# Moving the transposes of the next expert's rows into the middle of the gate/up product

### What does this kernel compute?

```python
hg = jnp.einsum('td,edf->tef', xb, w_gate_e)      # 1024 -> 256, 64 experts
hu = jnp.einsum('td,edf->tef', xb, w_up_e)
hid = jax.nn.silu(hg) * hu * combine[..., None].astype(xb.dtype)
routed = jnp.einsum('tef,efd->td', hid, w_down_e) # 256 -> 1024
...
out = routed + (jax.nn.silu(xb @ w_gate_s) * (xb @ w_up_s)) @ w_down_s
```

### What does the change do?

The eight transposes of the next expert's rows move from behind the gate/up products to between their two halves, with two buffers each of `xgT_h` and `xgT_l`. ScalarE makes `xgT_h` ahead of the SiLU, and VectorE makes `xgT_l` ahead of `hid`. The second pair of parts takes the place of the third buffer of down weights; the load of down weights e is issued when the down product of e-2 is done, and stands behind the load of gate/up of e+2 in SyncE's order.

```diff
-        xgT_h = sb("xgT_h", [P, NK, P], F32R, 24 * KB)
-        xgT_l = sb("xgT_l", [P, NK, P], F32R, 28 * KB)
...
-        dn = [sb(f"dn{b}", [P, 2, D], F32, at) for b, at in enumerate((0, 8 * KB, spot2[0]))]
+        dn = [sb(f"dn{b}", [P, 2, D], F32, 8 * KB * b) for b in range(2)]
+        at_xgt = (24 * KB, spot2[0])
+        xgT_h = [sb(f"xgT_h{n}", [P, NK, P], F32R, at) for n, at in enumerate(at_xgt)]
+        xgT_l = [sb(f"xgT_l{n}", [P, NK, P], F32R, at + 4 * KB) for n, at in enumerate(at_xgt)]
...
                 gu_load(2, 2)
-                dn_load(2, 2)
...
                 def next_dn(e, s):
-                    wait_in_loop(dn_done, ps_no * NEXP + e - 2)
-                    dn_load(e, s % 3)
+                    wait_in_loop(dn_done, ps_no * NEXP + e - 1)
+                    dn_load(e, s % 2)
...
                     for s in range(4, 10):
                         next_gu(6 * i + s, s)
-                        next_dn(6 * i + s - 1, s - 1)
+                        next_dn(6 * i + s - 2, s - 2)
+                next_dn(NEXP - 2, NEXP - 2)
                 next_dn(NEXP - 1, NEXP - 1)
...
                     if s < NEXP - 1:
                         high(u + 1, s + 1, i)
+                    xgt_hi((s + 1) % 2, T0 + u + 2)
                     act.wait_ge(gu_done, E0 + u + 1)
                     nc.scalar.activation(sg[:, :], ps[:, 2, 0:DE], ACT.Silu).then_inc(silu_ready, 1)
-                    xgt_hi(T0 + u + 2)
...
                         low(u + 1, s + 1)
+                    xgt_lo((s + 1) % 2, T0 + u + 2)
                     dve.wait_ge(gu_done, E0 + u + 1)
...
                     STT(hid[:, :], ps[:, 2, DE:2 * DE], cw[s % 6][:, :], sg[:, :], ALU.mult, ALU.mult).then_inc(hid_ready, 1)
-                    xgt_lo(T0 + u + 2)
...
                     for n in range(2):
                         pe.wait_ge(gu_low, 2 * (E0 + u) + n + 1)
                         for k in range(n * HK, (n + 1) * HK):
-                            ins = product(both, ((xgT_h[:, k, :], xgT_l[:, k, :]),
+                            ins = product(both, ((xgT_h[s % 2][:, k, :], xgT_l[s % 2][:, k, :]),
                                                  (gu_h[s % 2][:, :, k, :], gu_l[s % 3][:, :, k, :])), k, 0, k == 0, k == NK - 1)
+                        if n == 0:
+                            transposes((s + 1) % 2, R0 + 16 * (among(s + 1, i, 2) + 1))
                     ins.then_inc(gu_done, 1)
-                    transposes((s + 1) % 2, R0 + 16 * (among(s + 1, i, 2) + 1))
```

More of the change, by code:

```diff
@@ L391, in build @@
         gu_landed = [sem(f"gu_landed{b}") for b in range(3)]
-        dn_landed = [sem(f"dn_landed{b}") for b in range(3)]
+        dn_landed = [sem(f"dn_landed{b}") for b in range(2)]
         gu_high = sem("gu_high")
@@ L947, in _, with xgt_hi @@
             gate_sigmoid(0)
-            def xgt_hi(count):
+            def xgt_hi(n, count):
                 act.wait_ge(xgt_done, count)
-                nc.scalar.activation(xgT_h[:, :, :], ps[:, 0:2, :].rearrange("p b (k s) -> p (b k) s", k=HK),
+                nc.scalar.activation(xgT_h[n][:, :, :], ps[:, 0:2, :].rearrange("p b (k s) -> p (b k) s", k=HK),
                                      ACT.Copy).then_inc(xgt_high, 1)
@@ L990, in experts_of_pass @@
                 high(0, 0, 0)
-                xgt_hi(T0 + 1)
+                xgt_hi(0, T0 + 1)
                 experts_in_order(act, expert)
@@ L1411, in rows_of, with xgt_lo @@
                                         ALU.add).then_inc(rows_listed, 1)
-            def xgt_lo(count):
+            def xgt_lo(n, count):
                 dve.wait_ge(xgt_high, count)
-                TT(xgT_l[:, :, :], ps[:, 0:2, :].rearrange("p b (k s) -> p (b k) s", k=HK), xgT_h[:, :, :].bitcast(F32),
+                TT(xgT_l[n][:, :, :], ps[:, 0:2, :].rearrange("p b (k s) -> p (b k) s", k=HK), xgT_h[n][:, :, :].bitcast(F32),
                    ALU.subtract).then_inc(xgt_low, 1)
@@ L1456, in experts_of_pass @@
                 low(0, 0)
-                xgt_lo(T0 + 1)
+                xgt_lo(0, T0 + 1)
                 S0 = ps_no * (16 * NEXP // 2)
@@ L1870, in down @@
                     pe.wait_ge(hidt_ready, E0 + v + 1)
-                    pe.wait_ge(dn_landed[s % 3], ps_no * (16 * turns(s % 3, 3)) + 16 * (among(s, i, 3) + 1))
+                    pe.wait_ge(dn_landed[s % 2], ps_no * (16 * turns(s % 2, 2)) + 16 * (among(s, i, 2) + 1))
                     wait_any(pe, y_ready_x, E0 + v)
@@ L1874, in down @@
                         for k in range(2):
-                            ins = mm(aux[:, 2 + c, :], hidT[:, k, :], dn[s % 3][:, k, c * W:(c + 1) * W], start=(k == 0),
+                            ins = mm(aux[:, 2 + c, :], hidT[:, k, :], dn[s % 2][:, k, c * W:(c + 1) * W], start=(k == 0),
                                      stop=(k == 1))
```

### What did one profiled run look like?

The page is one execution under the profiler, slowest core; times in us unless marked ns, Lnnn a source line. Parts: engine busy times, 40 slices in busy tenths (PEclk is TensorE's granted clock), DMA queues, the critical chain, the costliest instruction groups (busy, mean ns, idle before and its releaser), DMA issues.

```text
span 1409.2 us, 17153 instructions
## 1 busy us (share of the span) xinstructions
PE 1311.8 (93%) x5869; PEld 1000.3 (71%) x5869; DVE 822.2 (58%) x1283; ACT 631.4 (45%) x654; POOL 198.4 (14%) x196
## 2 busy tenths in 40 slices
PE   6999999999999989969999999999999999998971
PEld 5887777778788877856767777776676676675760
DVE  3324353433343456577776767667767667664498
ACT  3321341531334224235656566565566565564221
POOL 2000002000000003321222121121121121121100
PEclk9999999999999999989999999999999999999986
DMA  6321211112332523538999999999998999994961
GB/s 227 103 90 60 89 60 60 60 60 93 117 104 94 169 90 120 224 138 323 362 362 360 350 361 350 354 349 350 344 339 327 356 340 351 356 342 152 363 252 60
DMA packets 82409, 319.18 MB, mean 226 GB/s; under 512 B 16232, under 2 KB 19904, under 8 KB 57408
## 3 DMA queue, kind: packets, MB, share of 16 engines
q1 hardware_dynamic: 57728, 273.69, 53.0%
q0 software_dynamic: 18784, 33.63, 6.5%
q10 hardware_dynamic: 5856, 11.34, 2.3%
HBM read 314.40 MB, written 38.80 MB: 251 GB/s over the span
## 4 chain that ended last, share of the span: by engine, by line
PE 75%; DVE 10%; DMA 9%; issue 3%; ACT 2%; SPq 0%; DVEq 0%; ACTq 0%
PE ps L1580 19%; PE ps L1582 18%; PE ps L1581 18%; PE aux L1875 11%; DMA gu<-in_w_up_e 9%; PE ps L1846 3%; DVE yt L1506 2%; ACT gu_h L965 1%; PE ps L1766 1%; DVE state L1137 1%; PE aux L1898 1%; DVE xgT_l L1415 1%; DVE gu_l L1449 1%; PE aux L1660 1%; DVE xres L1429 1%
## 5 line engine op out<-in xcount | busy, mean ns | idle before, releaser
L1449 DVE TENSOR_TENSOR gu_l<-gu,gu_h 128x2048 fp32r<-128x2048 f32 x128 | 288.2, 2291 | 169.9 <-ACT gu_h L965 169.9
L965 ACT ACTIVATE gu_h<-gu 128x2048 fp32r<-128x2048 f32 x128 | 238.1, 1912 | 47.6 <-DMA gu<-in_w_up_e 47.3
L1875 PE MATMUL aux<-dn,hidT 128*128 128x512 f32 x512 | 235.4, 603 | 1.2 <-ACT hidT L985 1.2
L1580 PE MATMUL ps<-gu_h,xgT_h 128*128 128x512 f32 x512 | 207.3, 405 | 18.9 <-DVE xgT_l L1415 16.6
L1035 DVE TENSOR_TENSOR w_l<-raw,w_h 128x2048 fp32r<-128x2048 f32 x41 | 94.0, 2292 | 197.9 <-ACT w_h L724 197.8
L1582 PE MATMUL ps<-gu_h,xgT_l 128*128 128x512 f32 x512 | 201.7, 394 | 0.0
L1581 PE MATMUL ps<-gu_l,xgT_h 128*128 128x512 f32 x512 | 200.9, 392 | 0.0
L724 ACT ACTIVATE w_h<-raw 128x2048 fp32r<-128x2048 f32 x48 | 91.7, 1916 | 192.5 <-PE ps L1582 185.5
L1875 PEld LDWEIGHTS aux<-dn,hidT 128*128 128x128 f32 x512 | 92.1, 190 | 93.2 <-issue 91.8
L971 ACT ACTIVATE y_sb<-aux 128x1024 f32<-128x1024 f32 x64 | 65.6, 1026 | 168.9 <-PE aux L1875 168.9
L687 POOL DMA_INDIRECT y_rows<-y_sb,ixs x64 | 65.9, 1030 | 511.1 <-ACT y_sb L971 371.3
(11 more groups left out here) (315 smaller groups left out, 2000.3 us busy)
## 6 DMA issues: line engine op xcount, KB each, us to landing
gu<-in_w_gate_e SPq DMA_DIRECT2D x64, 1024.0 KB, 7.0
gu<-in_w_up_e SPq DMA_DIRECT2D x64, 1024.0 KB, 16.4
dn<-in_w_down_e SPq DMA_DIRECT2D x64, 1024.0 KB, 15.9
raw<-in_w_in SPq DMA_DIRECT2D x28, 1024.0 KB, 5.1
yt<-y_rows SPq DMA_DIRECT2D x3, 4096.0 KB, 16.2
raw<-in_w_pa SPq DMA_DIRECT2D x4, 1024.0 KB, 5.0
raw<-in_w_pb SPq DMA_DIRECT2D x4, 1024.0 KB, 5.1
raw<-in_w_out SPq DMA_DIRECT2D x4, 1024.0 KB, 4.9
```

The lines of the kernel that those rows point to most:

```text
L965: nc.scalar.activation(gu_h[s % 2][:, :, at, :], gu[s % 3][:, :, at, :], ACT.Copy).then_inc(gu_high, 1)
L1449: TT(gu_l[s % 3][:, :, at, :], gu[s % 3][:, :, at, :], gu_h[s % 2][:, :, at, :].bitcast(F32), ALU.subtract).then_inc(gu_low, 1)
L1580: mm(bank, a_h, b_h, start=first, stop=False)
L1875: ins = mm(aux[:, 2 + c, :], hidT[:, k, :], dn[s % 3][:, k, c * W:(c + 1) * W], start=(k == 0), stop=(k == 1))
```

### What were the times without the change?

| what | value |
|---|---|
| time, median of 3 runs | 1408.54 us (1403.79 to 1409.64) |
| the profiled execution: its time, its span | 1410.96 us, 1409.2 us |
| TensorE busy | 1311.8 us, 93% |
| VectorE busy | 822.2 us, 58% |
| ScalarE busy | 631.4 us, 45% |
| granted TensorE clock, mean | 0.967 of full speed |
| one `xgT_l` subtraction on VectorE | 1211 ns, 65 of them |
| one `xgT_h` copy on ScalarE | 1022 ns, 65 of them |
| one half of `gu_l` on VectorE | 2291 ns, 128 of them |
| down weights, issue to landing | 15.9 us median |
| chain that ended last | TensorE 75%, VectorE 10%, DMA 9% |

### Did it help?

Slower: a run takes 0.54% more time than it did.

The changed kernel took 1414.69 us (median of 20 runs, 1408.77 to 1424.02) against 1408.82 us before (20 runs, 1397.81 to 1412.4): ratio 1.0054, 95% interval 1.0037 to 1.0071 (the ratio is the estimate that goes with the interval; the two medians alone give 1.0042). The medians lie 5.9 us apart. The profiled execution took 1410.29 us, at the low end of its runs; its span is 1408.7 us, with TensorE busy 1304.8 us.

The account below looks back on a forecast made before the run. The prediction took TensorE and the DMA engines both to be near their limit. It summed 1408.5 us before, + 37 for costs and - 7 for the saved wait, to about 1438 us, range 1397 to 1482.

Parts of the forecast that it names:

- Bound by TensorE, with the DMA engines close behind: Between about 650 and 1300 us TensorE is never idle for long, one expert every 10.2 us, with DMA engines 95% busy.
- The gather as the price: Gathered rows, issued behind the scatter, land after the earlier transposes want them; TensorE stands 1.5 us in mid product.
- Its size: Landing shortens one us per us of period; period settles near 11.0 us against some 10.4 before, +35 us.
- What was saved: TensorE's wait for `xgT_l`, 6.9 us in 16 waits, can come off its path.
- Two buffers of down weights just enough: Down weights' load is issued where it was but needed one expert sooner, some 17 us later, just enough.
- a gate/up buffer freed later: Smaller cost: within the expert the gate/up buffer is freed about 1 us later.
- `hid` behind `xgT_l`: Smaller cost on VectorE: `hid` stands behind `xgT_l` (1.2 us), and TensorE needs `hid` before the next products.
- The way to the other side: Landing shortens once the DMA queue is less full, no stall stays: about 1396 us; faster by over 0.5% given 0.18.

### Why was the prediction right in direction and wrong in size?

**The cause.** The change made the kernel 5.9 us slower because it moved the transposes of the gathered rows 2.7 us earlier in the expert while the gather stayed where it was, behind the scatter. The rows are then late in 26 of 62 experts, and TensorE stands 0.7 us in the mean and 1.7 at most in mid product, 18.6 us in all. That wait took the place of another: before, TensorE lost 14.0 us to gate/up weights that landed too late. With both waits gone (gather issued ahead of the scatter, and one early wait for a scatter in every sixth expert relaxed) the changed kernel takes 1394.7 us and the kernel before 1394.6 us with the same edits, where the unedited kernel before took 1405.3 us beside them: the rest of the change makes no difference that these runs can tell.

**Bound by TensorE, with the DMA engines close behind: right.** The intervals of experts without a stall are 10.213 us (kernel before) and 10.265 us (changed kernel) with gather ahead of scatter and the wait relaxed, and the DMA engines' landing times decide what is lost above that.

**The gather as the price: right.** The prediction had the rows landing 1.5 us after TensorE wants them, 11.3 us after an issue that can't be earlier. They have 9.9 us, and the waits for `xg` appear in the profile after and not in the one before. With the transposes put back by about 2 us alone, the wait fell from 21.4 to 1.2 us (26 to 3 times, as the weight loads of the transposes show it) and the time to 1.0004 of the kernel before.

**Its size: the step that failed.** The prediction let the landing shorten by one microsecond for each microsecond of longer period, so that the period settled near 11.0 us, +35 us. Measured, the stalls for rows were 18.6 us. The mean interval (the first left out) rose from 10.44 to 10.57 us, and the median landing fell from 11.2 to 9.8 us: about eleven for one. The landing time was not one number that shifts a little. After a stall the next gathers landed fast, and at full pace they slowed again: from 800 us on, one after 11.2 us (a stall), then 7.3, 6.4, 9.7 and 10.7 us (the next stall). So most experts ran at full pace, and 26 of 62 paid. The likely reason lies in the weights' queue. In the kernel before it fell behind at full pace, from 10.2 us of landing in the first 100 us of the experts to 17 us in the last 300; after, with the stalls, it stayed at 9.4 us. That a stall lets the DMA engines catch up is argued from this, as no run varied the stall alone. The fixed 11.3 us, taken from a stretch at full pace, was no property of the gather.

**What was saved: under-counted, and misread.** The prediction set only the 6.9 us of waits for `xgT_l` against the cost. They were a part of the stalls that the new one replaced, 14.0 us, with the late weights behind them (47.3 us of ScalarE's waiting in 34 cases): VectorE splits the next weights ahead of `xgT_l`. With the transposes left in their old place and the weights on time (the kernel before, gather ahead of scatter, wait relaxed) no wait for `xgT_l` was left in the long stretch from 680 to 1280 us. There was nothing there for the move itself to win. What it did win is in the first interval, which went from 13.8 to 10.4 us, as TensorE no longer stood 1.74 us for the parts of expert 1 and went on at a granted clock of 1.00 instead of 0.50.

**Two buffers of down weights just enough: right.** The kernel before with this half of the change alone took 1408.3 us (1.0002 of the time without), with no wait for them. The small cost that the prediction set on a gate/up buffer freed later didn't show either: no wait for these weights is left in the changed kernel.

**`hid` behind `xgT_l`: right as a risk, idle here.** It shows only where VectorE is late: with the transposes behind the seventh block instead of the fourth, the weight loads of the transposes of `hid` waited 21.2 us for it, these transposes 2.5 us. A cost that the prediction did not have is 0.9 us in expert 0, where neither transposes nor a down product now cover the making of `hid`. Another is 0.05 us in each expert, 3.2 us in all: products cut in two blocks run 5.68 us in place of 5.56, and 0.07 us of it comes back between them and the down product.

**The way to the other side** was that the landing shortens and the period holds its pace to the end, at 1396 us. The changed kernel with the gather ahead of the scatter and the relaxed wait held its pace to the end, at 1394.7 us; but it needed the gather issued 2.6 us earlier. The shorter queue alone, 9.4 us of landing for the weights in the changed kernel as it is, did not do it.

### What carries over to other kernels?

When a consumer is moved earlier, look up when its input's transfer is issued and what stands ahead of it in its issuing engine's order: here 2.7 us of earlier use met a gather queued behind a scatter, and issuing the gather first, with one wait relaxed, took 0.7% off the kernel without the move, where the change alone added 0.5%. Before moving work to shorten a wait, ask what the waiting engine's own queue was waiting for: here `xgT_l` was late because weights were. Price a DMA wait against the wait that it replaces: where transfers are close to the limit, a new stall can take the place of an old one, so the loss is the difference of two stalls (18.6 against 14.0 us), not the new one. After any reorder look for waits that ask for a later event than the buffer needs; in the changed kernel one such wait in six experts cost all that the gather's place had won (1.0079 of the kernel before with it, 0.9915 without).

### What did the runs show of the hardware?

- The second of two indirect transfers issued 1.3 us apart lands later after its issue. Scatter first, in the kernel before: 8.8 us, and then 11.2 for the gather. Gather first: 8.6 to 9.2 us, and then 10.1 to 10.9 for the scatter. No run here had the indirect transfers alone. The Trainium skill ("DMA: Bandwidth & Descriptors", section "Queues, rings and completion order") says that a DMA engine takes turns between the queues that have work for it, a packet at a time. The shorter gather in the kernel after, 9.8 us with weights that land in 9.4, would fit that, but no run here shows the turns themselves.
- Whether the weights keep up goes with the order of the two. At about 350 GB/s and 10.21 us per expert they land 9.6 us after issue with the gather first. With the scatter first, in the kernel before, it is 10.2, 13.0 and 15.4 us in three successive stretches of 100 us from 640 us on, nearly all of it at the same 10.21 us per expert. What in the DMA engines makes that difference is open: no run moved the gather in time without moving it past the scatter.
